# A two-layer mixer and mixture-of-experts trunk: where GpSimd's order starts the copies of expert weights, which experts are copied, and the order of the first loads

## The diff under test

- The copies no longer come in a loop over blocks and places (`feed`), but each stands by itself at a place of GpSimd's order. Copy k now waits for copy k - 4.
- In the first layer six experts are copied (0, 1, 4, 7, 10, 13; twelve halves, with the mixer's four pieces 16 copies instead of 22), in the second ten (0, 1, 2, 4, 6, 7, 8, 10, 12, 13; 20 instead of 18). The others are loaded from float32: ten in the first layer, six in the second.
- The preparation of the pooling columns moves from ahead of the mixer into its order (`wturn`, `wmul`, `wcopy`, `wev`), and uses space in another buffer. The second layer's fold is done in four pieces of two chunks through two tiles, behind the loads of x tiles 7 to 14, instead of eight chunks at once ahead of x tile 7.
- Loads at the start have another order: the first block of transposed x and the first piece of input weights go first on GpSimd's queue, the conv parameters first on SyncE's. The conv's diagonal matrices are built in four parts.
- The written order of all four compute engines and the PSUM banks of the steps are new.

```diff
-PRE = [e for e in range(NE) if e % 2 == 0 or e == 1]
+PRE = [(0, 1, 4, 7, 10, 13), (0, 1, 2, 4, 6, 7, 8, 10, 12, 13)]
...
-NHALF = 2 * len(PRE)
+NHALF = [2 * len(p) for p in PRE]
...
-    pscr = lambda l: scr[:, l * 256:l * 256 + 256]
-    pbd = lambda l, j: view(scr, 512 + l * 128 + j * 64, 128, BF16)
+    pscr = lambda l: lnp[:, 2048 + l * 256:2304 + l * 256]
+    pbd = lambda l, j: view(lnp, 2560 + l * 128 + j * 64, 128, BF16)
...
-    def pe_start():
-
-        pe.wait_ge(s["dident"], 112)
-        for l in range(L):
-            for j in range(2):
-                take("X%d" % j, "a_wt", 2 * l + j + 1)
-                for kc in range(8):
-                    ins = pe.transpose(out=pT[j][:, kc * 128:(kc + 1) * 128], in_=wcb(l, kc, j), identity=identb[:, :])
-                ins.then_inc(s["p_wt"], 1)
-            pe.wait_ge(s["a_wt"], 2 * l + 2)
-            for m in range(4):
-                take(m, "v_wp", 4 * l + m + 1)
-                for kc in (2 * m, 2 * m + 1):
-                    for j in range(2):
-                        o = (kc % 2) * 256 + j * 128
-                        ins = pe.matmul(B[m][:, o:o + 128], wct(j, kc * 128, (kc + 1) * 128), pbd(l, j), start=True, stop=True)
-                ins.then_inc(s["p_wt"], 1)
 
...
+        def wturn(m):
+
+            pe.wait_ge(s["dident"], 48)
+            pe.wait_ge(s["dparp"], 96)
+            for j in range(2):
+                take("X%d" % j, "a_wt", 2 * m + j + 1)
+                for kc in range(8):
+                    ins = pe.transpose(out=pT[j][:, kc * 128:(kc + 1) * 128], in_=wcb(m, kc, j), identity=identb[:, :])
+                ins.then_inc(s["p_wt"], 1)
+
+        def wmul(m):
+
+            pe.wait_ge(s["a_wt"], 2 * m + 2)
+            for q in range(4):
+                bank = W_PART[m][q]
+                take(bank, "v_wp", 4 * m + q + 1)
+                for kc in (2 * q, 2 * q + 1):
+                    for j in range(2):
+                        o = (kc % 2) * 256 + j * 128
+                        ins = pe.matmul(B[bank][:, o:o + 128], wct(j, kc * 128, (kc + 1) * 128), pbd(m, j), start=True, stop=True)
+                ins.then_inc(s["p_wt"], 1)
 
...
-            zp(0, 0); uv(0, 0); zc(0, 0); zc(0, 1); gate(0, 0); conv(0, 0); conv(0, 1); turnY(0, 0); uv(0, 1); zs(0, 0); cm(0)
...
+            wturn(0); zc(0, 0); zc(0, 1); wmul(0); wturn(1); conv(0, 0); wmul(1); conv(0, 1); zs(0, 0); zs(0, 1); uv(0, 0); cm(0)
...
-    def act_start():
-        act.wait_ge(s["v_init"], 2)
-        act.wait_ge(s["dconst"], 96)
-        for l in range(L):
+    def fold(l, r):
+
+        act.wait_ge(s["dwo"], 128 if l == 0 else 160 + 32 * r)
+        if l == 0 and r == 0:
+            act.wait_ge(s["dconst"], 96)
+        if l and r == 0:
+            act.wait_ge(s["v_wp"], 8)
+        if l and r >= 2:
+            act.wait_ge(s["dwf"], 16 * (r - 1))
+        for kc in (2 * r, 2 * r + 1):
+            ac(wo(kc, 0, 1024) if l == 0 else wfo(kc % 4), xtile(9 + kc if l == 0 else 15 + kc % 2), AF.Identity, scale=mg(l, kc), sem=s["a_fo"])
+
+    def act_mixer(l):
+        def wcopy(m):
             for j in range(2):
-                act.wait_ge(s["p_wt"], 6 * l + j + 1)
+                act.wait_ge(s["p_wt"], 6 * m + j + 1)
                 ac_copy(wct(j, 0, 1024), pT[j][:, :], s["a_wt"])
 
-    def fold(l, chunks):
-
-        for kc in chunks:
-            act.wait_ge(s["dwo"], 16 * (8 * l + 8))
-            if l and kc >= 4:
-                act.wait_ge(s["dwf"], 16)
-            ac(wo(kc, 0, 1024) if l == 0 else wfo(kc % 4), xtile(9 + kc), AF.Identity, scale=mg(l, kc), sem=s["a_fo"])
-
-    def act_mixer(l):
...
+        def wev(m):
+
+            for q in range(4):
+                dve.wait_ge(s["p_wt"], 6 * m + 3 + q)
+                to = wbuf[:, 8192 + q * 512:8704 + q * 512] if m == 0 else scrb[:, 3584 + q * 512:4096 + q * 512]
+                tt(to.rearrange("p (a c) -> p a c", a=2), B[W_PART[m][q]][:, :].rearrange("p (a c) -> p a c", a=2),
+                   pscr(m).rearrange("p (o c) -> p o c", o=1).to_broadcast([128, 2, 256]), ALU.mult, s["v_wp"])
+
...
     def pool_start():
-        pool.dma_start(out=identb[:, :], in_=ident_d).then_inc(s["dident"], 16)
-        pool.dma_start(out=maskT[:, :], in_=maskT_d).then_inc(s["dident"], 16)
-        pool.dma_start(out=band[:, :], in_=band_d).then_inc(s["dident"], 16)
+        for out, in_ in ((identb[:, :], ident_d), (maskT[:, :], maskT_d), (band[:, :], band_d)):
+            pool.dma_start(out=out, in_=in_).then_inc(s["dident"], 16)
+        xload(0)
+        pool.dma_start(out=wbuf[:, WCUT[1]:WCUT[2]], in_=wm_d[0, :, WCUT[1]:WCUT[2]]).then_inc(s["dw1"], 16)
         pool.wait_ge(s["v_init"], 1)
         for l in range(L):
             to = wbuf[:, 8192:10240] if l == 0 else scrb[:, 3584:5632]
-            pool.dma_start(out=to, in_=wm_d[l, :, 8192:10240]).then_inc(s["dident"], 16)
-            pool.dma_start(out=view(scr, 512 + l * 128, 256, BF16).rearrange("p (j d) -> p j d", j=2),
-                           in_=pbd_d[l].rearrange("(j p) d -> p j d", p=128)).then_inc(s["dident"], 16)
-        xload(0)
-        for q in (1, 0, 3):
+            pool.dma_start(out=to, in_=wm_d[l, :, 8192:10240]).then_inc(s["dparp"], 16)
+            pool.dma_start(out=view(lnp, 2560 + l * 128, 256, BF16).rearrange("p (j d) -> p j d", j=2),
+                           in_=pbd_d[l].rearrange("(j p) d -> p j d", p=128)).then_inc(s["dparp"], 16)
+        for part in range(4):
+            pool_taps(0, part)
+        for q in (0, 3):
             pool.dma_start(out=wbuf[:, WCUT[q]:WCUT[q + 1]], in_=wm_d[0, :, WCUT[q]:WCUT[q + 1]]).then_inc(s["dw%d" % q], 16)
         xload(1)
         pool.dma_start(out=rwb[:, :].rearrange("p (k n) -> p k n", k=8), in_=rw_d.rearrange("(k p) n -> p k n", p=128)).then_inc(s["dparp"], 16)
+        pool.dma_start(out=pwb[:, :].rearrange("p (k n) -> p k n", k=2), in_=cf_pw_d[0].rearrange("(k p) n -> p k n", p=128)).then_inc(s["dparp"], 16)
 
     def pool_params(l):
 
-        if l:
-            pool.wait_ge(s["p_pw"], NT)
-            pool.wait_ge(s["p_cv"], 2 * NBLK * l)
+        pool.wait_ge(s["p_pw"], NT)
         pool.dma_start(out=pwb[:, :].rearrange("p (k n) -> p k n", k=2), in_=cf_pw_d[l].rearrange("(k p) n -> p k n", p=128)).then_inc(s["dparp"], 16)
-        pool.wait_ge(s["dident"], 112)
-        pool.wait_ge(s["dpar"], 64 * (l + 1))
-        for a in range(0, 62, 16):
-            m = min(16, 62 - a)
-            ins = pool.tensor_tensor(
-                out=dgm[:, a * 128:(a + m) * 128].rearrange("p (k c) -> p k c", c=128),
-                in0=identb[:, :].rearrange("p (o c) -> p o c", o=1).to_broadcast([128, m, 128]),
-                in1=ppb[:, PP_DW + a:PP_DW + a + m].rearrange("p (k o) -> p k o", o=1).to_broadcast([128, m, 128]), op=ALU.mult)
+
+    def pool_taps(l, part):
+
+        if part == 0:
+            pool.wait_ge(s["dident"], 48)
+            pool.wait_ge(s["dpar"], 64 * (l + 1))
+            if l:
+                pool.wait_ge(s["p_cv"], 2 * NBLK * l)
+        a = 16 * part
+        m = min(16, 62 - a)
+        ins = pool.tensor_tensor(
+            out=dgm[:, a * 128:(a + m) * 128].rearrange("p (k c) -> p k c", c=128),
+            in0=identb[:, :].rearrange("p (o c) -> p o c", o=1).to_broadcast([128, m, 128]),
+            in1=ppb[:, PP_DW + a:PP_DW + a + m].rearrange("p (k o) -> p k o", o=1).to_broadcast([128, m, 128]), op=ALU.mult)
         ins.then_inc(s["g_dg"], 1)
 
     def cast(k):
 
-        l, n = (0, k) if k < NHALF + NWM else (1, k - NHALF - NWM)
-        if k >= 2:
-            pool.wait_ge(s["dcast%d" % (k % 2)], 16 * (k // 2))
-        if n < NHALF:
-            e, h = PRE[n // 2], n % 2
+        l, n = (0, k) if k < NHALF[0] + NWM else (1, k - NHALF[0] - NWM)
+        if k >= 4:
+            pool.wait_ge(s["dcast%d" % (k % 4)], 16 * (k // 4))
+        if n < NHALF[l]:
+            e, h = PRE[l][n // 2], n % 2
             ins = pool.dma_start(out=ewb_d[l][e, h * 64:(h + 1) * 64, :], in_=ew_d[l, e, h * 64:(h + 1) * 64, :])
         else:
-            h, (a, c) = (n - NHALF) // 2, ((0, 8192), (10240, 16384))[(n - NHALF) % 2]
+            h, (a, c) = (n - NHALF[0]) // 2, ((0, 8192), (10240, 16384))[(n - NHALF[0]) % 2]
             ins = pool.dma_start(out=wm1_d[h * 64:(h + 1) * 64, a:c], in_=wm_d[1, h * 64:(h + 1) * 64, a:c])
-        ins.then_inc(s["dcast%d" % (k % 2)], 16)
+        ins.then_inc(s["dcast%d" % (k % 4)], 16)
 
     def pool_mixer(l):
...
-        def feed(c, p):
-
-            k = 4 * c + p
-            if k < (NHALF + NWM if l == 0 else NHALF):
-                cast((NHALF + NWM) * l + k)
-
-        pool.wait_ge(s["v_par"], l + 1)
-        if l:
+        first = 0 if l == 0 else NHALF[0] + NWM
+        if l == 0:
+            pool.wait_ge(s["v_init"], 2)
+        else:
...
-            vpw(0, 0); rpw(0, 0); csum(0); vpw(0, 1); cadd(0); vpw(0, 2); rpw(0, 1); rpw(0, 2); feed(0, 0); sadd(0); cpw(0, 0)
```

(96 more changed lines are left out.)

355 lines of the change are left out of this document (164 added, 191 removed).

## The computation

```python
D_MODEL = 1024; BATCH = 4; SEQ = 4096; DEPTH = 2; N_EXPERTS = 16; TOP_K = 2; D_EXPERT = 512

def hybrid_mixer(x, w_in, ...):
    z = x @ w_in                                   # (B,S,2048)
    y = concatenate([
        spatial_gating_mixer(z_a, ...),            # u * (lower-triangular w_s @ LN(v)), chunks of 128
        conformer_conv_mixer(z_b, ...),            # a*sigmoid(g), 31 taps, LN, silu, @ pw
        multiscale_pool_mixer(z_c, w_grp, scale),  # trailing means of 2, 4, 8, 16, @ w_grp, * scale
        short_gated_conv_mixer(z_d, ...)])         # b * conv3(c * h)
    return group_rms_norm(y, mix_norm_g) @ w_o

def grouped_moe(x, router_w, router_b, w_gate, w_up, w_down):
    ...                                            # best group of 4 experts, top 2 in it, softmax gates
    for e in range(N_EXPERTS):
        h = silu(xt @ w_gate[e]) * (xt @ w_up[e])
        y = y + dense_gates[:, e:e + 1] * (h @ w_down[e])

def reference(x, ...):
    for l in range(DEPTH):
        m = hybrid_mixer(x, ...)
        x = layer_norm(ALPHA * x + m, ln1_g[l], ln1_b[l])
        f = grouped_moe(x, router_w, router_b, exp_w_gate[l], exp_w_up[l], exp_w_down[l])
        x = layer_norm(ALPHA * x + f, ln2_g[l], ln2_b[l])
    return x
```

## Baseline

| | |
|---|---|
| median of 3 runs | 2129.85 us (2121.12 to 2130.89) |
| the profiled execution | 2132.72 us, span 2131.7 us |
| spans of the cores | 2093.8 to 2131.7 us |
| busy PE / DVE / ACT / POOL | 60% / 49% / 26% / 24% |
| chain that ended last | DMA 42%, DVE 20%, PE 19%, issue 7% |
| of it, DMA `ew<-exp_w` | 21% |
| of it, DMA `yg<-s_scr,s_ysl` | 11% |

### Profiler output for the unedited kernel

The page is one execution under the profiler, slowest core; times in us unless marked ns, Lnnn a source line. Parts: engine busy times, 40 slices in busy tenths (PEclk is TensorE's granted clock), DMA queues, the critical chain, the costliest instruction groups (busy, mean ns, idle before and its releaser), DMA issues.

```text
span 2131.7 us, 27530 instructions; the slowest of 8 cores (2093.8 to 2131.7 us)
## 1 busy us (share of the span) xinstructions
PE 1287.5 (60%) x7534; PEld 694.7 (33%) x7534; DVE 1047.3 (49%) x2282; ACT 555.2 (26%) x950; POOL 504.1 (24%) x644
## 2 busy tenths in 40 slices
PE   3463466747507777787213565969851989999300
PEld 2231233324304344344101332434531545455100
DVE  4132645357633343344523755666663343434598
ACT  1232404123402122121100415344431212122122
POOL 4011222222320141111223212232421111111244
PEclk8786788878758899999556686979765877878655
DMA  9798999992256989999999999210124698888661
GB/s 173 221 194 203 176 128 107 115 130 34 107 142 184 235 216 243 238 247 252 211 178 151 119 109 118 52 42 1 42 100 143 187 256 253 224 234 234 223 226 79
DMA packets 85141, 347.85 MB, mean 163 GB/s; under 512 B 10928, under 2 KB 26032, under 8 KB 68656
## 3 DMA queue, kind: packets, MB, share of 16 engines
q0 software_dynamic: 36288, 191.89, 51.4%
q1 hardware_dynamic: 48688, 154.04, 22.5%
HBM read 372.23 MB, written 148.23 MB: 244 GB/s over the span
## 4 chain that ended last, share of the span: by engine, by line
DMA 42%; DVE 20%; PE 19%; issue 7%; SPq 4%; ACT 3%; POOL 2%; another core or an unknown queue 2%; DVEq 1%; POOLq 0%; ACTq 0%
DMA ew<-exp_w 21%; DMA yg<-s_scr,s_ysl 11%; PE pb L704 7%; PE pb L359 5%; PE pb L681 5%; DVE s_xtok L1001 4%; DVE s_scr L1006 3%; SPq L1749 2%; DMA s_xtok<-yg 2%; DMA s_xy<-xg 2%; DMA s_xtok<-wm 2%; DVE s_xtok L1012 2%; DMA s_wbuf<-wm 2%; DVE s_sm L1032 2%
## 5 line engine op out<-in xcount | busy, mean ns | idle before, releaser
L704 PE MATMUL pb<-s_xy,s_wbuf 128*128 128x352 bf16 x2048 | 359.9, 336 | 8.4 <-DMA s_wbuf<-exp_w 5.7
L359 PE MATMUL pb<-s_wbuf,s_xy 128*128 128x512 bf16 (+1 forms) x1064 | 266.6, 414 | 115.9 <-ACT s_xy L725 52.5
L725 ACT COPY s_xy<-pT 128x1024 bf16<-128x1024 bf16 (+3 forms) x212 | 172.8, 815 | 387.7 <-PE pT L666 182.0
L681 PE MATMUL pb<-s_wbuf,s_scrb 128*128 128x512 bf16 (+1 forms) x768 | 219.8, 438 | 85.2 <-DVE s_scrb L1001 54.3
L704 PEld LDWEIGHTS pb<-s_xy,s_wbuf 128*128 128x128 bf16 x2048 | 208.4, 104 | 128.5 <-issue 10.3
L1692 POOL DMA_INDIRECT yg<-s_scr,s_ysl x96 | 91.8, 956 | 516.6 <-DVE s_scr L1006 488.7
L359 PE MATMUL pb<-s_xy,s_wbuf 128*128 128x512 bf16 (+2 forms) x800 | 175.9, 380 | 34.1 <-ACT s_scr L725 30.0
L359 PEld LDWEIGHTS pb<-s_wbuf,s_xy 128*128 128x128 bf16 x1064 | 116.1, 112 | 244.2 <-issue 184.7
L1012 DVE SCALAR_TENSOR_TENSOR s_xtok<-s_xtok,s_sm,s_lnp 128x1024 f32<-128x1024 f32 x100 | 130.9, 1309 | 103.1 <-POOL s_sm L1492 91.2
L1006 DVE TENSOR_SCALAR s_scr<-pb,s_gsl 128x512 f32<-128x512 f32 (+1 forms) x192 | 143.9, 749 | 66.9 <-PE pb L681 57.6
L1001 DVE TENSOR_TENSOR s_scrb<-s_scr,pb 128x352 bf16<-128x352 f32 x128 | 66.7, 521 | 221.1 <-ACT s_scr L719 215.1
(11 more groups left out here) (151 smaller groups left out, 1466.7 us busy)
## 6 DMA issues: line engine op xcount, KB each, us to landing
ew<-exp_w POOLq DMA_DIRECT2D x36, 1536.0 KB, 29.3
s_wbuf<-ew SPq DMA_DIRECT2D x54, 1024.0 KB, 8.7
s_wbuf<-exp_w POOLq DMA_DIRECT2D x42, 1024.0 KB
s_xy<-xg SPq DMA_DIRECT2D x32, 516.0 KB, 10.7
s_wbuf<-yg SPq DMA_DIRECT2D x32, 512.0 KB, 11.1
s_xtok<-yg POOLq DMA_DIRECT2D x26, 512.0 KB, 17.0
xg<-s_gov SPq DMA_DIRECT2D x2, 5808.0 KB, 47.4
s_xtok<-x SPq DMA_DIRECT2D x17, 512.0 KB, 16.3
```

The costliest lines, as they stand in the source:

```text
L359: ins = pe.matmul(out, a, b, start=n == 0, stop=n == len(pairs) - 1)
L681: ins = pe.matmul(B[4 + nh][0:nj, :], scrb[:, h0 + fc * CAP + j * 128:h0 + fc * CAP + j * 128 + nj], wbuf[:, base + 8192 + fc * 1024 + nh ...
L704: ins = pe.matmul(bank[:, 0:CAP], wbuf[:, w0 + kc * 512 + fc * 128:w0 + kc * 512 + (fc + 1) * 128], xgT(k, kc * CAP, (kc + 1) * CAP), star ...
L725: A.done(act.copy(out=out, in_=in_), sem)
```

## Measured

Faster: a run takes 7.7% less time than it did.

| | before | after |
|---|---|---|
| median | 2125.48 us (2117.86 to 2130.89) | 1960.22 us (1958.9 to 1966.87) |
| ratio | | 0.9231 (0.9191 to 0.9271) |
| span of the slowest core | 2131.7 us | 1957.8 us |

The page of the kernel after: the busy shares in 40 slices of 49 us, the chain that ended last by lines, and two of the DMA issues (count, KB each, median us to landing).

The account below looks back on a forecast made before the run. The prediction took both mixers to be held by GpSimd's order, with small steps behind waiting copies. Its terms, -35 - 30 - 10 + 20 - 5 = -60 us, gave 2070 us, range 2015 to 2125.

Parts of the forecast that it names:

- GpSimd's order holds both mixers: Both mixers: GpSimd's small steps stand behind copies waiting for an earlier copy, idling 84.2 us in the first, 107.4 in the second.
- The second mixer gives 30 us: Second mixer, 1140 to 1345 us: TensorE's share rises from 57% to about 75%; 49 us gained, taken as 30.
- the waits that were to take over: Both mixers: other waits (VectorE, the granted clock) take over, so gains of 47 and 49 us are taken as 35 and 30.
- the uncut estimate: Second mixer: TensorE's 117 us of work take 156 us instead of 205, 49 us gained before the cut to 30.
- The first mixer gives 35 us: First mixer: six of 22 copies fewer, TensorE's share rises from 63% to about 75%; 47 us gained, taken as 35.
- More loads from float32 cost the first layer's experts 20 us: First layer's experts: three more loaded from float32, 45 us more DMA in all, of which about 20 us shows.
- The second layer's experts give 5 us back: Second layer's experts: one expert less is loaded from float32, which gives 5 us back.
- Four copies under way help to spread them: Copies of expert weights: four may be under way, and they are spread over idle DMA time; no size of its own.
- The start gives 10 us: Start, 110 to 195 us: TensorE was busy 36 of 85 us, with the second layer's fold and zeroing in the way; about 10 us.
- The other side: Four queued copies delay gathers, scatters, row loads up to 30 us; first layer's experts lose 45 us; 2145 us; slower 0.11.

## Afterwards

### Why the prediction was wrong: the mechanism held, the second mixer was sized at a quarter

The main cause: in the kernel before, the copies of expert weights stood early and close together in GpSimd's order, and there they held gathers and small steps that all engines needed. With only the second mixer's copies put behind the gathers and one by one, in the old kernel, that mixer fell from 612.8 to 508.2 us on core 0 and the kernel took 2033.8 us instead of 2128.3 (ratio 0.9546, 0.9477 to 0.9615); done in both mixers, 1994.5 us (0.9363, 0.9297 to 0.9430), of a change that reaches 0.9231. With only the second mixer's copies put back to the old places, and copy k waiting for copy k - 2, the new kernel took 2085.8 us, against 1951.6 with the wait alone undone.

- **GpSimd's order holds both mixers.** Right, and the direction with it. The prediction had copies that wait for an earlier copy hold GpSimd's small steps, and all other engines with them. With the copies spread in the second mixer alone, TensorE's busy time in the 202 us of its middle rose from 114 to 164 us, from 56% to 81%.
- **The second mixer gives 30 us.** This is the step that failed: it gave 134 us on core 0 (612.8 to 478.5), 105 by the places alone; as a mean of cores 4 to 7 it gave 123 and 94. The term was sized from the stretch from 1140 to 1345 us alone, with TensorE's share to rise to 75%, and then cut from 49 to 30 for waits that might take over. Three things were missing. First, the head: from 1018 to 1142 us TensorE was busy for 29 of 124 us, because gathers of the expert outputs waited behind copies on their way; the prediction's sum has no term for this stretch. Putting just six copies back ahead of and among the gathers cost 52 us. The timeline of GpSimd in the kernel before shows it (start, length, operation, count, idle before and its cause; core 0):

```profile
1037.92 2.09 POOL L1542 DMA_DIRECT2D ew<-exp_w  x2
1039.00 4.62 POOL L1633 DMA_DIRECT2D s_xtok<-yg  x4
...
1062.90 0.59 POOL L1542 DMA_DIRECT2D ew<-exp_w  x1 [13.69 <-DMA ew<-exp_w]
1091.21 3.59 POOL L1633 DMA_DIRECT2D s_xtok<-yg  x4 [27.73 <-DMA s_xtok<-yg]
```

  The half of a gather that this one needs had been issued at 1039.0 us, right behind two copies: 52 us, against 28 in the same kernel with the copies behind the gathers, and less than 23 in the new kernel. The waits for gathers, 93.3 us in total in the second mixer, were not far below those for copies that the prediction counted (107.4 us), and it did not look at them. With the copies alone moved, the waits for copies were gone and those for gathers were 60.8 us. The Trainium skill (DMA: Bandwidth & Descriptors, section "Issuing engines are not separate DMA queues") says that DMAs of all engines run on the same 16 DMA engines and interleave; this trace agrees, with these DMA engines busy for 0.97 of the head while gather and copies were on their way together. Second, the share rose to 81%, not 75%; the waits that were to take over did not come. TensorE's granted clock did not hold it back either: it was 0.75 in the middle stretch before and 0.87 with the copies spread. TensorE's work hardly got shorter by this (on cores 0, 4 and 7 it was busy for 322 to 336 us of the second mixer before, and for 319 to 327 with the copies spread), so what was gained is waiting. Third, the fourteen copies behind the head cost 82 us when they were put back on top of the six, more than the 49 of the uncut estimate.
- **The first mixer gives 35 us.** It ended 53 us earlier (631.1 to 577.7), the start included. The new kernel with 22 copies ended it at 617.8, so the six copies fewer made 40 us. The places alone made 19 us in the old kernel. With the 10 us of the start the prediction had 45 of the 53 us, but not by its parts: places and number together gave 59 us where it had 35, and what came with them took 6 back where it had 10 for the start. That the sum fits is in part luck.
- **More loads from float32 cost the first layer's experts 20 us.** About right: 398.9 us, against 369.1 with nine experts copied, is 30 us on core 0 (25 as the mean of the eight cores), and 12 us over the 387.2 of before. The change of numbers nets to nothing: with nine experts copied in both layers the new kernel took 1962.9 us (0.9208, 0.9167 to 0.9249) against 1960.2 (0.9231, 0.9191 to 0.9271).
- **The second layer's experts give 5 us back.** 360.6 to 358.3 us, less than this stage moves between kernels that share it (347.5 to 358.3 us).
- **Four copies under way help to spread them.** Wrong as a reason, though no term hung on it. With the wait back at k - 2 the kernel took 1951.6 us (0.9172, 0.9112 to 0.9232), no slower. Spacing the copies did what the deeper window was credited with.
- **The start gives 10 us.** Not borne out. With 22 copies spread over the first mixer in either kernel, the old kernel's first mixer ended at 611.8 us and the new one's at 617.8; that comparison holds the start and the new orders of the other engines together. The new start has TensorE idle for its first 86 us, since the preparation of the pooling columns waits on a count that the last two small loads complete. In the old kernel TensorE was busy for 32 us in that time. The wait, in the kernel after (total us, times, longest; slowest core):

```profile
PE pT L392 <- DMA s_pwb<-cf_pw: 86.3, 1, 86.3
```

  ScalarE still waits for the second layer's rows behind the zeroing: 50.9 us before, 58.7 after (slowest core of each).
- **The other side** (gathers and scatters late behind four queued copies, 2145 us) had the right mechanism with the wrong kernel: late gathers behind copies were what the old kernel suffered from. In the new one nearly all gathers stand ahead of the copies, and GpSimd waits 0.2 us in all at copies, and the profile names no DMA for that.

What stays open: about 1.3% (28 us) lies between the old kernel with its copies spread in both mixers and the change. The new orders of the other engines are in it, as the second mixer's 508 to 511 us against 478 suggests. Most of this lies at the head: in its first 124 us TensorE was busy for 45 us in the old kernel with the copies spread and for 68 in the new one with k waiting for k - 2, and in the next 202 us for 164 and 163. No run took these orders alone.
